# First FFN tile between the turns of h2's halves, and the second tile's low part on another engine

**Trace summary.** One profiled execution on the slowest core, in us unless ns is written; L12 is line 12 of the kernel. 1 busy time (PEld: TensorE's weight loads), 2 busy tenths in 40 slices (PEclk: granted clock), 3 DMA queues, 4 the chain that ended last, 5 costly groups with the idle time before them and its releaser, 6 DMA issues.

```text
span 243.1 us, 3605 instructions; the slowest of 8 cores (240.5 to 243.1 us)
## 1 busy us (share of the span) xinstructions
PE 228.4 (94%) x1286; PEld 196.9 (81%) x1286; DVE 195.7 (81%) x314; ACT 173.0 (71%) x248; POOL 63.1 (26%) x71
## 2 busy tenths in 40 slices
PE   6499999999988997999999989999999999999994
PEld 6499999887767785889998767888888888888983
DVE  1658897797998999788997459998969969969782
ACT  2667896868799466488987199969839659479440
POOL 3000051019859575036665370000000000000000
PEclk9859999999999999999999999999999999999999
DMA  5999999653000450897400499999999999999302
GB/s 117 299 335 336 327 340 320 237 212 137 0 0 1 154 239 0 276 294 297 175 0 0 142 293 310 330 345 336 340 350 353 341 348 324 337 355 363 152 0 86
DMA packets 10001, 55.90 MB, mean 230 GB/s; under 512 B 1376, under 2 KB 1632, under 8 KB 4608
## 3 DMA queue, kind: packets, MB, share of 16 engines
q1 hardware_dynamic: 9952, 55.67, 67.7%
q0 software_dynamic: 32, 0.00, 0.0%
HBM read 55.15 MB, written 0.52 MB: 229 GB/s over the span
## 4 chain that ended last, share of the span: by engine, by line
PE 54%; DVE 11%; ACT 8%; issue 4%; DVEq 0%; ACTq 0%
PE ps L1657 14%; PE ps L1659 14%; PE ps L1658 14%; PE ps L2005 4%; PE ps L1992 3%; DVE kn L1418 2%; PE ps L1948 1%; PE ps L1949 1%; PE ps L1945 1%; DVE vv L1406 1%; ACT kn L1020 1%; ACT w_hi L850 1%; PE ps L2102 1%; ACT vv L995 1%; DVE ks L1398 1%
## 5 line engine op out<-in xcount | busy, mean ns | idle before, releaser
L1230 DVE TENSOR_TENSOR w_lo<-w_raw,w_hi 128x2048 fp32r<-128x2048 f32 x32 | 71.8, 2290 | 6.3 <-ACT w_hi L850 6.3
L850 ACT ACTIVATE w_hi<-w_raw 128x2048 fp32r<-128x2048 f32 (+2 forms) x44 | 72.6, 1692 | 1.3 <-DMA w_raw<-in_w 1.3
L796 POOL TENSOR_TENSOR w_lo<-w_raw,w_hi 128x1024 fp32r<-128x1024 f32 (+1 forms) x15 | 30.7, 2059 | 28.7 <-ACT w_hi L850 28.7
L1657 PE MATMUL ps<-w_hi,gT_hi 128*128 128x512 f32 (+1 forms) x96 | 36.5, 381 | 0.2 <-DVE w_lo L1230 0.2
L1658 PE MATMUL ps<-w_lo,gT_hi 128*128 128x512 f32 (+1 forms) x96 | 35.9, 374 | 0.0
L1659 PE MATMUL ps<-w_hi,gT_lo 128*128 128x512 f32 (+1 forms) x96 | 35.9, 374 | 0.0
L1657 PEld LDWEIGHTS ps<-w_hi,gT_hi 128*128 128x128 f32 x96 | 18.1, 188 | 3.8 <-DVE w_lo L1230 0.6
L1659 PEld LDWEIGHTS ps<-w_hi,gT_lo 128*128 128x128 f32 x96 | 18.1, 188 | 3.4
L1658 PEld LDWEIGHTS ps<-w_lo,gT_hi 128*128 128x128 f32 x96 | 18.1, 188 | 3.2
L1657 PE MATMUL ps<-w_kv_hi,x_hi 128*128 128x288 f32 (+1 forms) x64 | 19.2, 300 | 0.0
L1658 PE MATMUL ps<-w_kv_lo,x_hi 128*128 128x288 f32 (+1 forms) x64 | 18.9, 295 | 0.0
(11 more groups left out here) (232 smaller groups left out, 564.2 us busy)
## 6 DMA issues: line engine op xcount, KB each, us to landing
w_raw<-in_w SPq DMA_DIRECT2D x39, 1024.0 KB, 14.4
x_rows<-in_x_rows SPq DMA_DIRECT2D x7, 512.0 KB, 7.7
w_raw<-in_w SPq DMA_DIRECT2D x3, 768.0 KB, 16.5
x_raw<-in_x SPq DMA_DIRECT2D x2, 1024.0 KB, 13.7
w_kv_raw<-in_w_kv SPq DMA_DIRECT2D x2, 576.0 KB, 7.4
x_raw<-in_x SPq DMA_DIRECT2D x1, 1104.0 KB, 21.6
x_raw<-in_x SPq DMA_DIRECT2D x1, 576.0 KB, 7.9
x_raw<-in_x SPq DMA_DIRECT2D x1, 512.0 KB, 10.3
```

The lines of the kernel that those rows point to most:

```text
L796: pool.tensor_tensor(w_lo[s][:, c], w_raw[s][:, c], w_hi[hi_slot(n)][:, c].bitcast(F32), ALU.subtract).then_inc(w_lo_on_pool, 1)
L850: last = a.activation(w_hi[hi_slot(n)][:, c], w_raw[s][:, c], ACT.Copy, scale=gain)
L1230: last = d.tensor_tensor(w_lo[s][:, 0:w], w_raw[s][:, 0:w], w_h[:, 0:w].bitcast(F32), ALU.subtract)
L1657: pe.matmul(out, l_h, r_h, start=first, stop=False)
```

**Timings so far.**

| what | value |
|---|---|
| time, median of 3 (range) | 244.41 us (244.29 to 244.85) |
| time of the profiled execution | 244.89 us |
| span of its slowest core (6); all cores | 243.1 us; 240.5 to 243.1 us |
| granted PE clock from 130 to 200 us | 1.00 of full speed |
| PE, DVE, ACT, POOL busy, whole span | 94%, 81%, 71%, 26% |
| PE busy, 136 to 144 / 144 to 146 us | 7.42 of 8.00 / 1.54 of 2.00 us |
| PE busy, 148.5 to 151.5 / 151.5 to 200 us | 2.83 of 3.00 / 48.5 of 48.5 us |
| ACT busy, 144 to 151.5 us | 7.48 of 7.50 us |
| load of one 1 MB tile, issue to landing | 14.4 us (median of 39) |

**Computes.**

```python
h = concatenate([meta, x])
z = rms_norm(h, attn_norm_g) @ w_in
u_pool, c_q, c_kv, k_rope = split(z)
y = concatenate([multiscale_pool(u_pool, ...), mla_group(c_q, c_kv, k_rope, ...)])
h = h + y @ w_out                                   # "h2" in the kernel
g = rms_norm(h, ffn_norm_g)
h = h + (silu(g @ w_gate) * (g @ w_up)) @ w_down    # 1024 -> 2816 -> 1024, float32
return h[:, N_META:]
```

**Modification.** PE turns the first half of h2 ahead of the last block of the projection's second half (k = 7), then runs that block and the first gate tile T_FFN, and turns the second half of h2 only behind that tile. ACT makes the high parts of T_FFN ahead of the last turned sums and those of T_FFN + 1 (now in halves) behind them. The low part of T_FFN + 1 goes from DVE to POOL. DVE adds the second half of h2 behind the low parts of g's first half, and makes the low part of T_FFN + 2 ahead of those of g's second half.

```diff
-ON_POOL = range(T_POOL + 1, T_FFN + 1)
-IN_HALVES = range(T_OUT, T_FFN + 1)
+ON_POOL = range(T_POOL + 1, T_FFN + 2)
+IN_HALVES = range(T_OUT, T_FFN + 2)
...
# ACT
             turned_high(2)
+            for half in range(2):
+                split_hi(T_FFN, half)
             turned_high(3)
             for half in range(2):
-                split_hi(T_FFN, half)
-            split_hi(T_FFN + 1)
+                split_hi(T_FFN + 1, half)
...
# DVE
             turned_low(3)
-            for half in range(2):
+            def add_input(half):
...
+            add_input(0)
             for k in range(KT):
                 if k == KT // 2:
-                    split_lo(T_FFN + 1)
+                    add_input(1)
+                    split_lo(T_FFN + 2)
                 d.wait_ge(g_hi_ready, k + 1)
...
-            split_lo(T_FFN + 2)
             split_lo(T_FFN + 3)
...
# PE
+            def turn_h2(half):
+                pe.wait_ge(h2_ready, half + 1)
+                for i in range(4):
+                    k = 4 * half + i
+                    if half == 1:
+                        pe.wait_ge(g_lo_ready, i + 1)
+                    pe.transpose(ps[:, H2_BANKS[i], 0:P], h2[:, P * k:P * (k + 1)], ident[:, :]).then_inc(h2T_done, 1)
+
             for half in range(2):
                 for k in (5, 6, 7):
                     last = mix_out(k, half)
...
+                    if half == 1 and k == 6:
+                        turn_h2(0)
...
-            for half in range(2):
-                pe.wait_ge(h2_ready, half + 1)
-                for i in range(4):
...
             for n in range(T_FFN, N_TILES):
...
                 last.then_inc(w_used, 1)
+                if n == T_FFN:
+                    turn_h2(1)
```

More of the change, by code:

```diff
@@ L2077, in _ @@
                     pe.transpose(ps[:, H2_BANKS[i], 0:P], h2[:, P * k:P * (k + 1)], ident[:, :]).then_inc(h2T_done, 1)
+            for half in range(2):
+                for k in (5, 6, 7):
+                    last = mix_out(k, half)
+                    if half == 1 and k % 2 == 1:
+                        last.then_inc(w_used, 1)
+                    if half == 1 and k == 6:
+                        turn_h2(0)
+                if half == 0:
+                    last.then_inc(mixed_out, 1)
             def gate_up(c, part, kind):
```

**Predicted.** PE, never idle for long from 151.5 us, was to carry entry gains to the end: 1.5 us at most, cut by ACT's chain to 0.8 to 1.0 us, giving 243.5 us, range 243.0 to 244.1.

**After the run.** About level: a run takes 0.4% less time than it did.

The changed kernel takes 243.48 us (median of 6 runs, 243.09 to 243.84) against 244.47 us before (244.29 to 244.85, 6 runs): ratio 0.996, 95% interval 0.9948 to 0.9971, or 1.0 us less. The profiled execution took 243.84 us with a span of 242.1 us on its slowest core (6 again), 1.0 us less than before. All medians and ratios in this document leave out the executions in which a die ran at a lower granted clock (its slowest core had 0.81 to 0.91 of full speed, and the time was 11 to 25 us longer).

A forecast was written before the change was run, and what follows sets the result against it.

The forecast's parts named there:

- PE idle at the entry: At the FFN's entry, between h2's first turn and the first gate tile: PE idles 1.2 of 2.15 us.
- The third tile's stop: At the third FFN tile: PE waits some 0.3 us for its low part on DVE, starting at 151.31 us.
- Gate tile near 143.7: First FFN tile: starts near 143.7 us, as first turns move 0.7 us earlier; the four turns and idle time are hidden.
- ACT becomes the limit: ACT, full from 144 to 151.5 us: g's second half only 0.1 us earlier, fifth tile near 156.0 to 156.2.
- POOL must have finished two low parts: POOL ahead of the second tile: four halves of 2.37 us end near 146.6 us, just ahead of 146.9.
- The way to slower: Gate tile not ready early, starting at 145.3 us: fifth tile at 157.6, time 245.0 us; chance of slower 0.07.

**Why the prediction was right, and where its terms were off.**

The main cause of the 1.0 us (244.47 to 243.48 us): the first gate tile begins before h2's second half is summed and turned, 1.63 us earlier relative to the last fold of the attention sums (7.05 instead of 8.68 us behind it, on all 8 cores). Of these, 0.72 us are given back by the fifth FFN tile, which starts 19.47 instead of 20.38 us behind the fold; the 0.91 us left reach the end. The 0.72 us are a sum: from one tile's start to the next it is 0.31 us more at the second tile, as four turns now stand between, 0.26 less at the third, whose wait is gone, and 0.15 and 0.52 more at the fourth and fifth, which now wait for their low parts.

- PE idle at the entry, put at 1.2 us plus a wait of 0.3, hence 1.5 us to gain at most. The mechanism held, the size was low. With ACT's square of the second half left out, the fifth tile started 18.88 us behind the fold, 1.50 us earlier than before, with 0.2 us of a stop still in it, so some 1.7 us were there to gain. A stop costs more than its wait: the first matmul behind it holds PE 0.34 us instead of 0.23. The third tile's stop, put at 0.3 us, was worth about 0.45 with that. This didn't touch the forecast time, which was set by ACT's chain.
- Gate tile near 143.7, turns and idle time hidden. It held: 143.37 us in an execution whose fold came 0.31 us earlier, so the same instant. Turning the second half ahead of the gate tile instead cost 0.47 us at the fifth tile: PE then waited 1.2 us for DVE's sum.
- ACT becomes the limit: its second half of g would start only 0.1 us earlier, the fifth tile's low part be ready near 156.0, PE want it at 155.4, and the gain be 0.8 to 1.0 us. It held: 0.06 us earlier, PE stopped ahead of the fifth tile, gain 0.91. Taking 0.6 us of squares from ACT moved the fifth tile by 0.59 us and the time to 242.93 us, so ACT's chain is the cause and not just a name in the row. It wasn't wholly new as a limit: in the kernel before, the third tile's low part stood on DVE behind a sum that waited for ACT's squares (0.26 us, to 148.71 us).
- What it didn't see: a stop ahead of the fourth tile too. Its low part ended 6 hundredths before it started (152.41 and 152.47 us). It cost nothing at the end, as the fifth tile waited for the same chain.
- POOL must have finished two low parts just ahead of the second tile (146.6 against 146.9 us). The instant was right within 0.2 us (146.11, and 0.31 for the earlier fold), but the term did no work: with the second tile's low part back on DVE, the second tile started 0.28 us later and the fifth at the same 19.48. In the new order that move brings nothing.
- The way to slower, a gate tile that isn't ready early, was put at 245.0 us. With the high parts late and the second low part on DVE, but PE in the new order, the gate tile waited for POOL (8.68), the fifth came at 21.14 and the kernel took 245.4 us, against 244.68 us for the kernel before beside it. This was a real danger that ACT's reordering averts: with ACT's high parts early and only the second low part on DVE, the fifth came at 19.48.

The parts don't add up. With PE's old order, the early high parts with both low parts on POOL brought 0.57 us at the fifth tile, the early high parts alone 0.00; PE's and DVE's new order without them cost 0.76. Together they brought 0.91. In the old order the third tile waited for its low part, and the changes of DVE's work took that wait away. Whether it was the second tile's low part on POOL or the third tile's moved ahead of the sum on DVE, no run shows. In the new order the fifth tile waits for ACT, and the low part on POOL brings nothing there.

**What to carry to other kernels.**

Work moved to fill an idle stretch of the busiest engine pays up to the next operand that isn't ready: follow the chain three or four tiles on, through the engine that is full (here ACT), and size the gain there. Before a reordering, ask which operand the moved piece now needs earliest; half of a change may be worth nothing, or be a loss, without the other half. To see tenths of a microsecond, measure from a mark just ahead of the change on every core.

**What the runs showed of the hardware.**

A low part on DVE took longer while POOL was making one. In the changed kernel it began at 145.44 us, 0.67 before POOL's last ended (136.63 + 9.48 = 146.11), and took 2.82 us instead of 2.29; with the second turns ahead of the gate tile the overlap was 0.62 us (it began at 144.87, POOL ended at 145.49) and the length 2.77. Begun 0.06 us behind POOL's end, in the kernel with PE's order put back, it took 2.29. POOL's pieces stayed at 2.37 us each. So DVE lost 0.53 and 0.48 us, most of the overlap, and POOL, which had begun first, lost nothing. The Trainium skill, page "SBUF — State Buffer", section "Who interferes with whom", says that a DVE instruction with two SBUF inputs contends with a GpSimd instruction that reads SBUF, that the port pair which the two share is locked for one of them, and that the order of issue decides who is blocked. These rows agree, but for some 0.14 us of each overlap that was not lost. It cost nothing here, since DVE then waited 0.56 us for ACT, but by an estimate from these rows a low part on DVE that begins early in one of POOL's pieces of 2.37 us could lose some 2.2 us; no run shows it.

In these traces a PE that had stopped paid about 0.1 us beyond its wait: the first 512-column matmul took 0.50 us and the next began 0.34 us behind it (151.31 and 151.65 us in the kernel before), against 0.40 and 0.23 us in an unbroken run of them (154.21 and 154.44 us).
